# The second token tile routed first, row gathers from chunk 25, third tile's selections in the chunks, level exponentials in three parts

## The chip, the core and the metric

The kernel runs on one core of a Trainium2 chip. It is written in Bass: each engine has its own list of instructions, and the lists meet only at semaphores. PE is TensorE, ACT is ScalarE, DVE is VectorE, POOL is GpSimd and SP issues the panel DMAs. The metric is the device time in microseconds of one launch. 0.2% of it is 6.8 us.

## The reference

Two layers over 512 tokens of width 1024, batch 1. Each layer is a mixer (softmax attention with a forgetting gate over 8 heads, and a gated linear recurrence over 4 heads in chunks), a layer norm, and a feed forward part by retrieval of experts, with a gated side input:

```python
def peer_ffn(h, wq, keys, u, v):                  # for each block of 128 tokens
    q = (xb @ wq).reshape(128, 8, 2, 128)
    s = jnp.einsum('thpd,hpnd->thpn', q, keys)
    s1, i1 = lax.top_k(s[:, :, 0], 16);  s2, i2 = lax.top_k(s[:, :, 1], 16)
    top_s, pos = lax.top_k(s1[..., :, None] + s2[..., None, :], 16)   # of 256 pairs
    idx = take(i1[..., :, None] * 128 + i2[..., None, :], pos)        # of 16384 experts
    gate = jax.nn.softmax(top_s)
    act = jax.nn.gelu(einsum('thkd,td->thk', u[idx], xb), approximate=False)
    return einsum('thk,thkd->td', gate * act, v[idx])
```

```python
def hgrn2_chunkwise(q, k, log_f, v):              # the recurrence: decay between two tokens
    b = jnp.cumsum(lfc, axis=2)
    decay = jnp.exp(where(causal, b[t] - b[s], MASK))
    A = einsum('bhtk,bhsk,bhtsk->bhts', qc, kc, decay)
```

h is then normalised again with the sum of 2^0.5 h, the experts and sigmoid(h @ gate_w) * (p @ ple_w).

## The kernel before, in words

Each layer has these stages. (1) Projections of the mixer, panel by panel; a weight or an activation in float32 is split in a high and a low part, so a product is three matmuls. (2) The mixer's loop over 16 steps j: head j // 4 of the recurrence and token tile j % 4, beside two heads of the softmax attention with the same tile. For the recurrence, seven levels of differences of the running sum b are made by DVE (`exponents`, L1434 and L1435), exponentiated by ACT in place (`level_exps`, L917), and multiplied with keys and queries by DVE (`times_keys_queries`, L1446 and L1447), all of them one head ahead. DVE makes the low four levels of the next head in step 0 of a head and the high three in step 1; ACT exponentiates all seven at the end of step 1; DVE multiplies the low ones in step 2 and the high ones in step 3. ACT's softmax exponentials are L934. (3) The output projection, the norm, the queries and key scores, and the gate panels.

(4) The chunks of u. PE multiplies tokens 128 to 511 (tiles 1 to 3) with all 16384 rows of u, in 128 chunks of 128 experts; for each, SP loads a tile of u, ACT makes its high part (`split_u`, L1041), POOL its low part (L1239), in a ring of three. ACT splits chunk j + 3 once PE has finished chunk j, and applies Gelu to chunk j. Tile 0 goes another way: POOL gathers the 128 selected rows of u for each of its tokens (`gather_u`, L1220) in five buffers and DVE takes the products row by row (`dot`, L1694).

At the same time DVE selects experts. `key_tops` takes the 16 best keys of each half query (MAX8, FIND_INDEX8 and MATCH_REPLACE8, L1589 to L1596) in five parts for each quarter of a tile; `routing` (steps 5 to 18) adds pairs (L1608), selects 16 of them (L1618 to L1625), writes the shifted scores `gate_e` in step 8 (L1629), finds the experts head by head in steps 9 to 16 (L1634 to L1640), and in steps 17 and 18 writes either the indices `idx0` and gates of tile 0 (L1642) or the `table` of another tile (L1644 to L1656). ACT exponentiates `gate_e` at fixed places: once in the gate panels, and by `EXPONENTIALS` before chunks 14, 37 and 77. There is one `gate_e`, one `table` and one scratch `work`.

After chunks 22, 54 and 86 (`TURNS`) PE transposes the table of a tile (L836) and ACT copies it. From chunk 26 on, PE makes the gates of four tokens in each chunk as a product of two one-hot matrices (L846), which DVE makes (`one_hots`, L1684) and ACT weighs. After each one-hot pair DVE has an item from the remaining selections, and as many dots as the list `DOTS` says.

(5) The v stage: 128 products with rows of v, of w = gate x Gelu; tile 0's rows of v are gathered and added by DVE.

What sets the order is the code itself: each engine does its list in order and waits at the semaphores in it. Before the one-hots DVE's list is: key selections of tiles 0 and 1, routing of 0 (with the side input's eight pieces, `ple`), the rest of tile 1's keys, routing of 1, half of tile 2's keys, two dots. POOL waits at iteration 11 (`FIRST_GATHER`) for the indices of tile 0 and then issues gathers between its splits.

## Time and profile before

| | us |
|---|---|
| median of 3 runs | 3420.63 |
| lowest and highest | 3418.96, 3421.29 |
| the profiled execution | 3419.54 |
| its span, first to last instruction | 3417.7 |

| engine | busy us | share |
|---|---|---|
| PE | 3253.7 | 95% |
| DVE | 2574.4 | 75% |
| POOL | 2071.9 | 61% |
| ACT | 1386.1 | 41% |

The mean granted TensorE clock of the execution is 0.981 of full speed. In the first layer the mixer's loop lies at 206 to 310 us, the chunks of u at 544 to 1170, the v stage from there to about 1690. The second layer repeats it some 1686 us later. A granted clock of 1.00 in a window means 2.4 GHz all through it, and 0.5 means 1.2 GHz.

### The profile page before, as it was taken

The page shows a single profiled execution, that of the slowest core. Times are in us where ns is not written, and L with a number is a line of the kernel's source. Part 1 is how long each engine was busy: PE and PEld are TensorE (multiplying, and loading weights), DVE is VectorE, ACT ScalarE, POOL GpSimd, SP SyncE. Part 2 cuts the span into 40 slices and gives each one's busy share as a digit, 9 for nine tenths or more (in the row PEclk, how much of TensorE's full clock was granted, in tenths as well). Part 3 has the DMA queues.
Part 4 walks back from the last instruction along what each step waited for, and adds up shares of the span by engine and source line. Part 5 has one row for each costly group of instructions (what it writes and reads, how often), then busy time and mean ns, then how long its engine had stood idle before and what let it go on. Part 6 is the DMA issues. An engine that isn't in the chain of part 4 may idle for free. (4 is left out here: it accounts for less than half of the span.)

```text
span 3417.7 us, 47046 instructions
## 1 busy us (share of the span) xinstructions
PE 3253.7 (95%) x17370; PEld 2905.1 (85%) x17370; DVE 2574.4 (75%) x4646; ACT 1386.1 (41%) x2698; POOL 2071.9 (61%) x1388
## 2 busy tenths in 40 slices
PE   5999899899999999999989998999999999999996
PEld 4777689899999988888777776899999999888885
DVE  5965359996875588888877733699869666988887
ACT  1235013366666433333212431144666664333332
POOL 5921677666677755555479035766666776555552
PEclk9999899999999999999989998999999999999998
DMA  3310224578899999999723012256888999999994
GB/s 121 94 61 15 95 77 151 195 293 300 296 332 347 350 388 368 363 360 359 254 75 98 32 50 86 75 180 208 295 304 299 344 355 357 384 365 361 361 361 156
DMA packets 312676, 817.12 MB, mean 239 GB/s; under 512 B 22272, under 2 KB 119552, under 8 KB 309120
## 3 DMA queue, kind: packets, MB, share of 16 engines
q1 hardware_dynamic: 112256, 349.02, 29.5%
q0 software_dynamic: 73728, 268.47, 20.2%
q10 hardware_dynamic: 126464, 196.63, 16.5%
q8 instruction: 139, 2.28, 0.3%
q14 instruction: 89, 0.73, 0.1%
HBM read 712.84 MB, written 101.19 MB: 238 GB/s over the span
## 5 line engine op out<-in xcount | busy, mean ns | idle before, releaser
L1239 POOL TENSOR_TENSOR u_lo<-panel,u_hi 128x1024 fp32r<-128x1024 f32 x256 | 629.2, 2459 | 339.8 <-ACT u_hi L1041 335.7
L588 PE MATMUL ps<-hT_hi,u_lo 128*128 128x384 f32 x2048 | 704.6, 344 | 9.1 <-POOL u_lo L1239 9.1
L588 PE MATMUL ps<-hT_lo,u_hi 128*128 128x384 f32 x2048 | 688.1, 336 | 0.0
L588 PE MATMUL ps<-hT_hi,u_hi 128*128 128x384 f32 x2048 | 688.0, 336 | 0.0
L588 PE MATMUL ps<-v_hi,w_lo 128*128 128x512 f32 x1536 | 597.7, 389 | 0.1
L588 PE MATMUL ps<-v_hi,w_hi 128*128 128x512 f32 x1536 | 597.5, 389 | 0.0
L588 PE MATMUL ps<-v_lo,w_hi 128*128 128x512 f32 x1536 | 597.5, 389 | 0.0
L1191 POOL TENSOR_TENSOR ring_hi<-panel,cst 128x512 fp32r<-128x512 f32 x244 | 276.3, 1132 | 441.5 <-PE ps L568 266.0
L1256 POOL TENSOR_TENSOR v_lo<-panel,v_hi 128x1024 fp32r<-128x1024 f32 x128 | 313.4, 2449 | 377.7 <-ACT v_hi L1103 377.6
L1103 ACT CAST v_hi<-panel 128x1024 fp32r<-128x1024 f32 x256 | 269.5, 1053 | 636.3 <-PE ps L588 624.8
L1041 ACT CAST u_hi<-panel 128x1024 fp32r<-128x1024 f32 x256 | 268.2, 1048 | 446.2 <-PE ps L588 441.0
L1761 DVE TENSOR_TENSOR w_lo<-arena,w_hi 128x384 fp32r<-128x384 f32 x256 | 341.2, 1333 | 123.6 <-ACT w_hi L1123 105.4
L1684 DVE TENSOR_TENSOR arena<-ps,arena 128x512 f32<-128x512 f32 x384 | 247.1, 685 | 215.8 <-PE ps L846 208.7
L588 PEld LDWEIGHTS ps<-hT_hi,u_lo 128*128 128x128 f32 x2048 | 388.3, 190 | 9.8 <-POOL u_lo L1239 9.8
L588 PEld LDWEIGHTS ps<-hT_lo,u_hi 128*128 128x128 f32 x2048 | 388.2, 190 | 0.1
L588 PEld LDWEIGHTS ps<-hT_hi,u_hi 128*128 128x128 f32 x2048 | 387.0, 189 | 0.0
L1193 POOL TENSOR_TENSOR ring_lo<-panel,ring_hi 128x512 fp32r<-128x512 f32 x244 | 339.3, 1391 | 19.1
L588 PEld LDWEIGHTS ps<-v_hi,w_lo 128*128 128x128 f32 x1536 | 288.3, 188 | 60.5 <-issue 0.7
L588 PEld LDWEIGHTS ps<-v_lo,w_hi 128*128 128x128 f32 x1536 | 288.3, 188 | 59.8
L588 PEld LDWEIGHTS ps<-v_hi,w_hi 128*128 128x128 f32 x1536 | 288.3, 188 | 59.7
L1778 DVE SCALAR_TENSOR_TENSOR ps<-rows_mem,arena,ps 128x1024 f32<-128x1024 f32 x256 | 327.8, 1280 | 0.7
L1220 POOL DMA_INDIRECT rows_mem<-in_v_rows,arena x256 | 272.7, 1065 | 59.3 <-issue 47.9
(260 smaller groups left out, 5733.0 us busy)
## 6 DMA issues: line engine op xcount, KB each, us to landing
panel<-in_u SPq DMA_DIRECT2D x256, 512.0 KB
panel<-in_v SPq DMA_DIRECT2D x256, 512.0 KB
gate_scratch<-arena ACTq DMA_DIRECT2D x24, 2048.0 KB
act_scratch<-arena ACTq DMA_DIRECT2D x124, 384.0 KB
arena<-act_scratch ACTq DMA_DIRECT2D x62, 768.0 KB
arena<-gate_scratch ACTq DMA_DIRECT2D x62, 768.0 KB
panel<-in_w_in SPq DMA_DIRECT2D x28, 1024.0 KB, 5.2
panel<-in_wq SPq DMA_DIRECT2D x16, 1024.0 KB, 5.1
```

Source lines behind the costliest of these rows:

```text
L588: mm = nc.tensor.matmul(o, lhs[a], rhs[b_], start=(start and n == 0), stop=(stop and n == 2))
L1041: pr.mark(nc.scalar.copy(u_hi[:, j % URING].rearrange("p c n -> p (c n)"), u_tile(j)), u_hi_ready)
L1103: pr.mark(nc.scalar.copy(v_hi[:, j % VRING], v_tile(j)), v_hi_ready)
L1191: nc.gpsimd.tensor_tensor(r_hi[:, at], src, zeros, ALU.subtract).then_inc(ring_hi_ready.sem, 1)
L1193: nc.gpsimd.tensor_tensor(r_lo[:, at], src, r_hi[:, at].bitcast(F32), ALU.subtract).then_inc(ring_lo_ready.sem, 1)
L1220: pr.mark(nc.gpsimd.indirect_dma_start(out=dst, out_offset=None, in_=rows, in_offset=bass.IndirectOffsetOnAxis(ap=idx0[:, s:s + 1], axis=0 ...
L1239: pr.mark(nc.gpsimd.tensor_tensor(u_lo[:, j % URING].rearrange("p c n -> p (c n)"), u_tile(j), u_hi[:, j % URING].rearrange("p c n -> p (c ...
L1256: pr.mark(nc.gpsimd.tensor_tensor(v_lo[:, j % VRING], v_tile(j), v_hi[:, j % VRING].bitcast(F32), ALU.subtract), v_lo_odd)
L1684: last = nc.vector.tensor_tensor(hot[:, k % 2], iota_ps.rearrange("p (o n) -> p o n", o=1) .to_broadcast([P, CHUNK, NK]), places.to_broadc ...
L1761: pr.mark(nc.vector.tensor_tensor(w_lo[:, j % GROUP], wact(j // GROUP)[:, j % GROUP], w_hi[:, j % GROUP].bitcast(F32), ALU.subtract), w_lo ...
L1778: pr.mark(nc.vector.scalar_tensor_tensor(out=acc0, in0=v_rows_in[s % VBUF], scalar=wgt0[:, s:s + 1], in1=acc0, op0=ALU.mult, op1=ALU.add), ...
```

## The change

Of tiles 0 and 1 the second is now routed first. Its table is ready before tile 0's indices, and the first gather moves from iteration 11 to 25. The list before the one-hots no longer has the key selections of tile 2, which go into chunks 26 to 35 (two parts each), nor the early dots; tile 2's routing goes to chunks 36 to 49, dots begin at chunk 30 and are doubled in every second chunk from 80 on. ACT's exponential of tile 2 moves from chunk 37 to 41. In the mixer a head's level exponentials are done level by level, two, three and two of them in steps 1, 2 and 3, each right after a softmax exponential; the two semaphores count twice per head.

```diff
--- before.py
+++ after.py
@@ -31,12 +31,12 @@
 NG = DT // CHUNK
 FIRST_CHUNK = 26
 TURNS = {FIRST_CHUNK - 4: 1, FIRST_CHUNK + 28: 2, FIRST_CHUNK + 60: 3}
-EARLY_DOTS = 2
 LATE_DOTS = 6
-DOTS = [EARLY_DOTS]
+DOTS = [0]
 for chunk_ in range(NK - FIRST_CHUNK):
-    DOTS.append(min(DOTS[-1] + 1 + (chunk_ >= 58 and chunk_ % 2 == 0), SLOTS - LATE_DOTS))
-FIRST_GATHER = 11
+    DOTS.append(min(DOTS[-1] + (chunk_ >= 4) + (chunk_ >= 54 and chunk_ % 2 == 0), SLOTS - LATE_DOTS))
+FIRST_GATHER = 25
+ROUTED_AT = (1, 0, 2, 3)
 ADDED = [max(0, (tile_ - LATE_DOTS) * SLOTS // (NK - 1 - LATE_DOTS)) for tile_ in range(NK)]
 UBUF, VBUF = 5, 8
 URING, VRING = 3, 4
@@ -227,6 +227,9 @@
         def zed(hd, lev):
 
             return [piece[:, k, :] for piece in zed_pieces(hd) for k in range(piece.shape[1])][lev - 1]
+
+        LOW, HIGH = range(1, 5), range(5, LEVELS)
+        EXP_LEVELS = {1: (1, 2), 2: (3, 4, 5), 3: (6, 7)}
 
         ple_rows = rows_mem[:, 5:7, :]
         pT_rows = rows_mem[:, 7, :].rearrange("p (c t) -> p c t", t=T)
@@ -330,8 +333,8 @@
         pv_done = sig("pv_done", NS)
         fox_out = sig("fox_out", NS)
         NH = HH * NT
-        lev_ready = sig("lev_ready", HH)
-        lev_exp = sig("lev_exp", HH)
+        lev_ready = sig("lev_ready", 2 * HH)
+        lev_exp = sig("lev_exp", 2 * HH)
         z_ready = sig("z_ready", HH)
         rinv_ready = sig("rinv_ready", NS)
         gains_read = sig("gains_read", 1)
@@ -910,14 +913,18 @@
                                                     scale=-1.0, bias=b[:, hd, (i + 1) * P - 1:(i + 1) * P])
                 pr.mark(last, d_exp)
 
-                def level_exps(hd):
-
-                    act.wait_ge(lev_ready.sem, layer * lev_ready.per_layer + hd + 1)
-                    for piece in zed_pieces(hd):
-                        last = nc.scalar.activation(piece, piece, ACT.Exp)
-                    pr.mark(last, lev_exp)
-
-                level_exps(0)
+                def level_exps(hd, levels):
+
+                    act.wait_ge(lev_ready.sem, layer * lev_ready.per_layer + 2 * hd + (1 if levels[-1] in LOW else 2))
+                    for lev in levels:
+                        last = nc.scalar.activation(zed(hd, lev), zed(hd, lev), ACT.Exp)
+                        if lev in (LOW[-1], HIGH[-1]):
+                            pr.mark(last, lev_exp)
+
+                act.wait_ge(lev_ready.sem, layer * lev_ready.per_layer + 2)
+                for piece in zed_pieces(0):
+                    last = nc.scalar.activation(piece, piece, ACT.Exp)
+                pr.mark(last, lev_exp, 2)
                 act.wait_ge(hdec_ready.sem, layer * hdec_ready.per_layer + 1)
                 for k, dst in enumerate((fqT, fkT)):
                     for m in range(4):
@@ -975,6 +982,8 @@
                         fox_copy(2 * j - 2)
                     if j < NH:
                         fox_exps(2 * j)
+                        if j % NT in EXP_LEVELS and j // NT + 1 < HH:
+                            level_exps(j // NT + 1, EXP_LEVELS[j % NT])
                     if j >= 1:
                         fox_scaled(2 * j - 2)
                         fox_copy(2 * j - 1)
@@ -985,8 +994,6 @@
                             decay_copy(j - 1)
                         hg_copy(j - 1)
                         fox_scaled(2 * j - 1)
-                    if j % NT == 1 and j // NT + 1 < HH:
-                        level_exps(j // NT + 1)
 
                 act.wait_ge(fox_out.sem, layer * fox_out.per_layer + NS)
                 for i in range(NT):
@@ -1122,7 +1129,7 @@
                         act.wait_ge(y_done.sem, layer * y_done.per_layer + j - GROUP + 1)
                     pr.mark(nc.scalar.copy(w_hi[:, g], wact(n)[:, g]), w_hi_ready)
 
-                EXPONENTIALS = {14: 1, FIRST_CHUNK + 11: 2, FIRST_CHUNK + 51: 3}
+                EXPONENTIALS = {14: 1, FIRST_CHUNK + 15: 2, FIRST_CHUNK + 51: 3}
                 for j in range(2, URING):
                     split_u(j)
                 for j in range(NK):
@@ -1433,12 +1440,11 @@
                         mid = bb[:, :, 0, m - 1:m].to_broadcast([P, T // (2 * m), m])
                         nc.vector.tensor_tensor(dd[:, :, 0, :], mid, bb[:, :, 0, :], ALU.subtract)
                         last = nc.vector.tensor_tensor(dd[:, :, 1, :], bb[:, :, 1, :], mid, ALU.subtract)
-                    if levels[-1] == LEVELS - 1:
-                        pr.mark(last, lev_ready)
+                    pr.mark(last, lev_ready)
 
                 def times_keys_queries(hd, levels):
 
-                    dve.wait_ge(lev_exp.sem, layer * lev_exp.per_layer + hd + 1)
+                    dve.wait_ge(lev_exp.sem, layer * lev_exp.per_layer + 2 * hd + (1 if levels[-1] in LOW else 2))
                     for lev in levels:
                         m = 2 ** (lev - 1)
                         zz, kk, qq = (x_.rearrange("p (g a m) -> p g a m", a=2, m=m)
@@ -1447,8 +1453,6 @@
                         last = nc.vector.tensor_tensor(zz[:, :, 1, :], zz[:, :, 1, :], qq[:, :, 1, :], ALU.mult)
                     if levels[-1] == LEVELS - 1:
                         pr.mark(last, z_ready)
-
-                LOW, HIGH = range(1, 5), range(5, LEVELS)
 
                 dve.wait_ge(hdec_ready.sem, layer * hdec_ready.per_layer + 1)
 
@@ -1649,7 +1653,7 @@
                             dve.wait_ge(table_turned.sem, layer * table_turned.per_layer + i - 1)
                         step(nc.vector.tensor_copy(table[:, 0:2, :], exp_u[:]))
                     if k == 18:
-                        dve.wait_ge(sel_exp.sem, layer * sel_exp.per_layer + i + 1)
+                        dve.wait_ge(sel_exp.sem, layer * sel_exp.per_layer + ROUTED_AT[i] + 1)
                         step(nc.vector.tensor_reduce(gsum[:, 0, :], gate_e[:], AX_X, ALU.add))
                         step(nc.vector.reciprocal(gsum[:, 1, :], gsum[:, 0, :]))
                         to = gate0.rearrange("p (h k) -> p h k", k=TOPK) if i == 0 else gate
@@ -1698,36 +1702,31 @@
                 queries(0)
                 queries(1)
                 for q in range(NT):
-                    for i in range(2 if q < 3 else 1):
+                    for i in (0, 1) if q < 3 else (1,):
                         for part_ in range(5):
                             key_tops(i, q, part_)
                     if q + 2 < NT:
                         queries(q + 2)
                 for k in range(5, 19):
-                    routing(0, k)
+                    routing(1, k)
                     if k in (7, 8):
                         for g in range(2 * k - 14, 2 * k - 12):
                             ple(g)
                     if 13 <= k < 17:
                         ple(k - 9)
                 for part_ in range(5):
-                    key_tops(1, 3, part_)
+                    key_tops(0, 3, part_)
                 for k in range(5, 19):
-                    routing(1, k)
-                for q in range(2):
-                    for part_ in range(5):
-                        key_tops(2, q, part_)
-                for s in range(EARLY_DOTS):
-                    dot(s)
+                    routing(0, k)
 
                 dve.wait_ge(iota_ready.sem, layer * iota_ready.per_layer + 1)
                 for k in range(NG):
                     one_hots(k)
-                    if k < 5:
+                    if k < 10:
                         for part_ in (2 * k, 2 * k + 1):
-                            key_tops(2, 2 + part_ // 5, part_ % 5)
-                    if 6 <= k < 20:
-                        routing(2, k - 1)
+                            key_tops(2, part_ // 5, part_ % 5)
+                    if 10 <= k < 24:
+                        routing(2, k - 5)
                     if 27 <= k < 47:
                         key_tops(3, (k - 27) // 5, (k - 27) % 5)
                     if 46 <= k < 60:
```

On DVE, first layer, this is what stands where the first of two routings ends: before, tile 0 with its indices (`arena<-expert` is `idx0`) and then tile 1's last keys,

```order
L1669 TENSOR_TENSOR lng<-lng,ng 128x512
L1673 SCALAR_TENSOR_TENSOR h<-h,lng 128x512
L1642 TENSOR_SCALAR arena<-expert 128x128
L1653 TENSOR_REDUCE gsum<-gate_e 128x8
L1654 RECIPROCAL gsum<-gsum 128x8
L1656 TENSOR_TENSOR arena<-gate_e,gsum 128x128
L1589 MAX arena<-arena 128x8 x4
```

and after, tile 1 with its table, and then tile 0's last keys.

```order
L1673 TENSOR_TENSOR lng<-lng,ng 128x512
L1677 SCALAR_TENSOR_TENSOR h<-h,lng 128x512
L1648 CAST work<-expert 128x128
L1649 TENSOR_SCALAR work<-work 128x128
L1650 TENSOR_SCALAR work<-work 128x128
L1654 CAST table<-work 128x256
L1657 TENSOR_REDUCE gsum<-gate_e 128x8
L1658 RECIPROCAL gsum<-gsum 128x8
L1660 TENSOR_TENSOR table<-gate_e,gsum 128x128
L1593 MAX arena<-arena 128x8 x4
```

The table and its three additional casts now stand ahead of the second selection; the index instruction has gone to its end.

On DVE again, the end of the second routing and what follows it up to the first one-hots (`arena<-ps,arena 128x512`). Before:

```order
L1646 TENSOR_SCALAR work<-work 128x128
L1650 CAST table<-work 128x256
L1653 TENSOR_REDUCE gsum<-gate_e 128x8
L1654 RECIPROCAL gsum<-gsum 128x8
L1656 TENSOR_TENSOR table<-gate_e,gsum 128x128
```

with twelve rows of key selections behind it, and then

```order
L1694 ISA state,arena<-arena,ps 128x1024
L1694 ISA arena 128x1
L1694 ISA state,arena<-lng,ps 128x1024
L1694 ISA arena 128x1
L1684 TENSOR_TENSOR arena<-ps,arena 128x512 x2
L1589 MAX arena<-arena 128x8 x4
```

After:

```order
L1646 TENSOR_SCALAR arena<-expert 128x128
L1657 TENSOR_REDUCE gsum<-gate_e 128x8
L1658 RECIPROCAL gsum<-gsum 128x8
L1660 TENSOR_TENSOR arena<-gate_e,gsum 128x128
L1688 TENSOR_TENSOR arena<-ps,arena 128x512 x2
L1593 MAX arena<-arena 128x8 x4
L1595 MAX_INDEX work<-arena 128x8 x4
L1688 TENSOR_TENSOR arena<-ps,arena 128x512 x2
L1597 MATCH_REPLACE arena<-arena 128x128 x4
L1593 MAX arena<-arena 128x8 x4
```

The one-hots follow the routing at once, and the keys stand between them.

On ACT, in the mixer's loop, the step in which the level exponentials (`lng`, `pTs` and `arena` of 512, 1024 or 2048 columns) of a head stood. Before:

```order
L934 ACTIVATE work,psum_p<-ps,nmax 128x256
L951 ACTIVATE arena<-ps,rinv 128x64
L944 COPY work<-ps 128x128
L934 ACTIVATE work,psum_p<-ps,nmax 128x256
L961 COPY kdT<-ps 128x128
L968 COPY arena<-ps 128x128
L970 ACTIVATE rows_mem,ssq<-arena 128x128
L951 ACTIVATE arena<-ps,rinv 128x64
L917 ACTIVATE lng<-lng 128x2048
L917 ACTIVATE pTs<-pTs 128x1024
L917 ACTIVATE arena<-arena 128x512
L944 COPY work<-ps 128x256
```

After, the same step and the start of the next:

```order
L941 ACTIVATE work,psum_p<-ps,nmax 128x256
L920 ACTIVATE lng<-lng 128x512 x2
L958 ACTIVATE arena<-ps,rinv 128x64
L951 COPY work<-ps 128x128
L941 ACTIVATE work,psum_p<-ps,nmax 128x256
L968 COPY kdT<-ps 128x128
L975 COPY arena<-ps 128x128
L977 ACTIVATE rows_mem,ssq<-arena 128x128
L958 ACTIVATE arena<-ps,rinv 128x64
L951 COPY work<-ps 128x256
L941 ACTIVATE work,psum_p<-ps,nmax 128x384
L920 ACTIVATE lng<-lng 128x512 x2
```

The first two levels have moved ahead of a scaled copy (`arena<-ps,rinv`), and the others have left this step.

## Rows read from the trace of the kernel before

**Rows 1.** Page, busy time: engine, us (share of the span) xinstructions.

```profile
PE 3253.7 (95%) x17370; PEld 2905.1 (85%) x17370; DVE 2574.4 (75%) x4646; ACT 1386.1 (41%) x2698; POOL 2071.9 (61%) x1388
```

**Rows 2.** Who waited for whom, 538 to 680 us: total, times, longest.

```profile
ACT gate_e L1134 <- DVE gate_e L1629: 9.9, 1, 9.9
...
PE ps L836 <- DVE table L1656: 5.6, 1, 5.6
...
PE ps L588 <- POOL u_lo L1239: 4.7, 1, 4.7
```

**Rows 3.** The same view, 2220 to 2370 us, second layer.

```profile
PE ps L836 <- DVE table L1656: 5.5, 1, 5.5
```

**Rows 4.** Busy us (xinstructions) by engine in stretches; granted clock, DMA share, GB/s.

```profile
620.14:626.50 6.36, 6.36 (x26) 6.36 (x27) 6.26 (x4) 1.66 (x3) 6.14 (x2) 0.68 0.70 225
626.50:630.66 4.16, 4.16 (x26) 4.16 (x25) 4.06 (x4) 1.44 (x2) 2.77 (x1) 1.00 0.68 226
...
652.86:660.15 7.29, 7.29 (x29) 7.29 (x30) 7.05 (x44) 0.48 (x2) 0.00 (x0) 0.62 0.15 58
```

**Rows 5.** Timeline of ACT: start us, us, instruction [idle before <-releaser].

```profile
615.98 0.31 ACT L1134 ACTIVATE gate_e<-gate_e 128x128 f32<-128x128 f32 x1 [9.86 <-DVE gate_e L1629]
```

**Rows 6.** Timeline of DVE, 586 to 653 us.

```profile
587.92 0.69 DVE L1669 TENSOR_TENSOR lng<-lng,ng 128x512 f32<-128x512 f32 x1
...
595.62 1.90 DVE L1596 CAST kdT<-work 128x64 f32<-128x64 uint32 x1
...
598.03 3.16 DVE L1608 TENSOR_TENSOR work<-kdT 128x128 f32<-128x128 f32 x1
...
615.66 0.29 DVE L1629 TENSOR_TENSOR gate_e<-sel_s 128x128 f32<-128x128 f32 x1
...
652.51 0.29 DVE L1656 TENSOR_TENSOR table<-gate_e,gsum 128x128 f32<-128x128 f32 x1
```

**Rows 7.** Timeline of POOL, 583 to 592 us.

```profile
583.35 2.67 POOL L1239 TENSOR_TENSOR u_lo<-panel,u_hi 128x1024 fp32r<-128x1024 f32 x1 [1.77 <-ACT u_hi L1041]
590.40 1.09 POOL L1220 DMA_INDIRECT arena<-in_u_rows,arena  x1 [4.38 <-DVE arena L1642]
```

**Rows 8.** Busy us by engine, four heads of layer one, then of two.

```profile
212.43:224.89 12.46, 10.85 (x79) 8.60 (x79) 10.65 (x41) 9.00 (x26) 0.00 (x0) 0.86 0.01 2
236.89:251.77 14.88, 12.93 (x98) 11.10 (x96) 10.79 (x41) 9.47 (x27) 0.00 (x0) 0.89 0.00 0
263.84:278.67 14.83, 12.97 (x98) 11.06 (x96) 10.80 (x41) 9.43 (x27) 0.00 (x0) 0.88 0.01 1
290.72:302.56 11.84, 11.58 (x98) 9.60 (x97) 6.29 (x27) 6.04 (x24) 0.00 (x0) 1.00 0.01 2
1898.80:1912.52 13.72, 10.72 (x78) 8.65 (x78) 10.62 (x41) 9.00 (x26) 0.00 (x0) 0.88 0.00 1
1924.59:1938.23 13.64, 11.62 (x99) 9.62 (x97) 10.70 (x41) 9.20 (x27) 0.00 (x0) 1.00 0.01 2
1950.23:1965.07 14.84, 12.98 (x98) 11.14 (x96) 10.80 (x41) 9.44 (x27) 0.00 (x0) 0.89 0.00 1
1977.12:1988.68 11.56, 11.31 (x98) 9.52 (x97) 6.29 (x27) 6.03 (x24) 0.00 (x0) 1.00 0.00 0
```

**Rows 9.** Timeline of ACT in the mixer, heads two and four.

```profile
241.76 1.91 ACT L917 ACTIVATE lng<-lng 128x2048 f32<-128x2048 f32 x1 [1.27 <-DVE arena L1435]
...
244.53 0.61 ACT L917 ACTIVATE arena<-arena 128x512 f32<-128x512 f32 x1
...
298.31 0.31 ACT L951 ACTIVATE arena<-ps,rinv 128x64 f32<-128x64 f32 x1 [1.54 <-PE ps L671]
```

**Rows 10.** Page, costliest groups: line engine op xcount | busy, mean ns | idle before, releaser.

```profile
L1684 DVE TENSOR_TENSOR arena<-ps,arena 128x512 f32<-128x512 f32 x384 | 247.1, 685 | 215.8 <-PE ps L846 208.7
```

**Rows 11.** Timeline of DVE at the end of the chunks.

```profile
1159.64 1.22 DVE L1694 CUSTOM_DVE_ANT_0 state<-lng,ps 128x1024 bf16<-128x1024 f32 x1 [3.52 <-DMA lng<-in_u_rows,arena]
...
1172.74 1.23 DVE L1768 TENSOR_TENSOR v_lo<-panel,v_hi 128x1024 fp32r<-128x1024 f32 x1 [11.87 <-ACT v_hi L1103]
```


## The prediction

> **What bounds the kernel now.** I read the page first. TensorE (PE) is busy 95% of the span, every other engine 75% or less [rows 1], so a shorter time has to come out of the few places where PE stands still or runs at the lower clock. The view of who waited for whom, cut to the first 30 chunks of u, names two such places in each layer: PE waits 4.7 us for a low part of u made by GpSimd (hole A), and 5.6 us for the table of the second tile before it can transpose it (hole B) [rows 2]; in layer two the latter is 5.5 us [rows 3]. The windows show what follows each hole: the 24 products of a chunk take 4.16 us at clock 1.00, but the chunk after hole A takes 6.36 us at a granted clock of 0.68, and the stretch after hole B (three transposes and a chunk) 7.29 us at 0.62; below 1.00 part of the stretch ran at 1.2 in place of 2.4 GHz [rows 4]. So a hole costs its own length plus 6.36 - 4.16 = 2.2 us. The timelines give their causes. Hole A: ScalarE (ACT) stood 9.86 us at the exponential of chunk 14 until DVE had selected the other tile (615.66), and the u copies for GpSimd stood behind it [rows 5, 6]. Hole B: DVE has the table ready at 652.51 + 0.29 = 652.8, while chunk 22 is over at about 647 [rows 2, 6]. Last I read the mixer by heads: from the second to the fourth pair of each head (the stretches run from one softmax exponential to another) heads one to three take 12.46 to 14.88 us, and head four, which has no level exponentials, 11.84 and 11.56 [rows 8].
>
> **The change part by part.**
>
> *Second tile first.* The table is now made by the selection that used to be tile 0's, which ended about 590 (GpSimd, which had stood 4.38 us for its indices, issued the first gather at 590.40 [rows 7]). The transposes at about 647 no longer wait. Gone are 5.6 us and the 2.2 us of low clock: 7.8 us per layer. What is late next is the first one-hot, needed by PE after chunk 26. DVE is through with tile 0 at about the old 652.8, then makes the one-hots at 0.69 us each [rows 10], so they stand by 655; PE, without hole B, ends chunk 26 at 647 + 0.8 + 4 x 4.16 = 664. Nine us are left. Bounds of this term: 5.6 (if the low clock comes anyway) to 7.8.
>
> *Gathers from chunk 25.* GpSimd waits for indices at iteration 25 instead of 11. They are ready at about 651 (the old table at 652.5, less three casts). The low part of chunk 26 is then issued by 653 and done 2.67 us later [rows 7], before 656; PE asks for it at 660. No cost, 4 us of cover, and beyond it one for one.
>
> *Hole A.* ACT still waits at chunk 14 for the second selection. That one now stands behind the table's three additional casts (about 0.25 us each with their waits, 0.9 in all; the nearest row is the 0.29 us of L1656 [rows 6]). Against that stands what DVE loses to GpSimd: L1596 took 1.90 us and L1608 3.16, and two more L1608 were like it, while their like take 0.2; four such stalls are 10.4 us between 590 and 615. Each of them ended when a low part of u ended on GpSimd. In that stretch GpSimd was catching up with five splits after its wait for the indices [rows 7]. Now it doesn't stop, so its splits fall every 4.16 us from 583.35: at 587.5, 591.7, 595.8, 600.0 and 604.1. Laid over DVE's list they meet L1669 (which ran free at 587.92 and now ends near 590.5, +1.9), one cast of the table (+2.5), L1596 (+1.5) and one L1608 (+2.4): 8.3 in place of 10.4. Sum: -10.4 + 8.3 + 0.9 = -1.2 us for the selection and for hole A. Which of them meet depends on tenths of a us, so the bounds are one meeting more (+2.8 - 1.2 = 1.6 us slower) and hole A wholly gone with its low clock (4.7 + 2.2 = 6.9 us faster); I take 1.2 faster, the value of the laid-out list.
>
> The Trainium skill, "SBUF — State Buffer", section "SBUF: two separate sides", has the pair of ports as an exclusive lock: a DVE operation with two SBUF inputs, or in a two-port mode, and one of GpSimd that reads SBUF block each other for the whole instruction. By that rule the stalls of [rows 6] depend on phase alone and moving a split moves a stall, as the trace agrees (3.16 us for a 128x128 add). Were there no such rule, the additional casts alone would count, and hole A would grow by 0.9 rather than shrink by 1.2: 4.2 us later over both layers.
>
> *Third tile's selections and the row products in the chunks.* Two key selections (10 parts, 1.1 us each) and the early dots leave the stretch before the one-hots and enter chunks 26 to 35, and the third tile's routing moves four chunks on. DVE waited 208.7 us for PE before one-hots over the two layers [rows 10], so it has room on average; a chunk with products lasts 5.05 us, and one-hots, two parts and a dot make 1.3 + 2.2 + 1.2 = 4.7. Routing chunks come to about 5.4 and eat 0.4 us each of a lead of some 4 us, as they did before. The third routing gets two additional dots of 1.22 us [rows 11], inside the lead. Cost 0, and up to 2 us per layer if a lead runs out.
>
> *End of the chunks.* Nine dots instead of five are left after the last one-hots. They ended at 1160.86, and DVE then stood 11.87 us for the first v [rows 11]. The last gather ahead of it is now issued two or three iterations later, so the last dot ends near 1170 against 1172.7. Cost 0, but that cover is thin.
>
> *Level exponentials spread.* Before, one lump of 3.3 to 3.4 us per head (1.91 for 2048 columns down to 0.61 for 512 [rows 9]) stood ahead of the next softmax exponential. Now seven of 512 columns, about 1.1, 1.6 and 1.1 us, go in after the softmax exponentials of three pairs, where ACT is idle anyway: 1.54 us in head four [rows 9]. The lump is worth, over heads one to three, 42.17 us less 3 x 11.84 = 6.65 in layer one and 42.20 - 3 x 11.56 = 7.52 in layer two [rows 8]. All of it can't come, since DVE also has the level differences to make there (10.7 us busy against 6.29). The least with that load is head one's 12.46 [rows 8], 86% of it DVE. I take 12.46 for all three: 42.2 - 37.4 = 4.8 us per layer. Bounds: nothing (the new exponentials wait for their differences or push the copies), and 7.
>
> **Sum.** 7.8 + 1.2 + 4.8 = 13.8 us per layer, 27.6 for two. The profiled execution took 3419.5 us (span 3417.7); 3391.9. The median of the runs is 1.1 above it: 3393.
>
> **The rivals.**
>
> *R1, hole A goes too.* Two of the meetings miss: DVE selects by 612 or earlier, PE finds its u, the clock stays up. For it: GpSimd no longer catches up. Against: the layout above. 5.7 us per layer more: 3382.
>
> *R2, only half comes.* The mixer keeps its heads, because PE is busy 11.58 of 11.84 us even without the lump and DVE adds its own [rows 8]: 9.0 per layer, 3403. With the one more meeting at hole A, 6.2 per layer, 3408.
>
> *R3, the wait moves on.* GpSimd's wait for indices at iteration 25 or the first one-hots are late by more than their cover, and hole B comes back there. It needs tile 0's selections 4 to 9 us later than laid out. Then 6.0 per layer stay: 3409; if nothing comes in the mixer either, 3418, no change.
>
> *R4, slower: the start of the v stage.* Each dot left over waits for its own gather: 3.52 idle and 1.22 busy [rows 11] make 4.7. Nine in a row from 1146 end at 1189, 16.5 us after the first v could be taken, in both layers 33 us: 3426 with the gains above. It decides where the leftover dots aren't finished by 1172.7. Against it: the gathers are issued ahead, five buffers deep, so not each dot waits.
>
> **Chances.** Forecast 0.50, R1 0.17, R2 0.23, R3 0.05, R4 0.05. The forecast's own range is 3387 to 3400. The range 3379 to 3408 takes in R1 and R2 and leaves out R3, R4 and the ends. A measurement of this kernel tells from no change what is over 0.2% (6.8 us): faster 0.92 (forecast, R1, R2 and most of R3), within 0.2% 0.04, slower 0.04.
>
> **What would show it.** PE's wait for the table before its transposes gone in both layers, and no low clock there; GpSimd's first gather issued near 651, with no wait of PE behind it; ACT's wait at chunk 14 still there, 8 to 9 us, with PE's hole at 3 to 4; pair stretches of heads one to three near 12.5; DVE still idle before the first v. I am wrong on the order if a hole of PE stands near chunk 25 or at the first v, on the mixer if its heads stay above 13.5, on hole A if it isn't within 2 to 6.5 us.

## The result, and the profile after

The changed kernel takes 3407.48 us in the median of 7 runs (3405.3 to 3411.06), beside 3420.3 (3418.96 to 3421.66) for the kernel before: a ratio of 0.9964 with a 95% interval of 0.9955 to 0.9973. It is faster by 12.8 us where 27 were forecast. The profiled execution took 3406.51 us (span 3404.7, mean granted clock 0.986). The page's busy line, beside [rows 1]:

```profile
PE 3242.5 (95%) x17370; PEld 2892.2 (85%) x17370; DVE 2584.0 (76%) x4646; ACT 1386.8 (41%) x2726; POOL 2068.0 (61%) x1388
```

To find the places I took the start of the Gelu of each chunk of u, of the softmax exponentials and of the v stage's first splits in both timelines and subtracted. What each stretch gained against the kernel before, us, a minus for a loss:

| stretch | layer one | layer two | forecast |
|---|---|---|---|
| ahead of the mixer's loop | +0.7 | 0 | 0 |
| the mixer's loop | +5.2 | +4.7 | +4.8 |
| from there to chunk 0 | +1.1 | -0.5 | 0 |
| chunks 0 to 20 (hole A) | +1.8 | +1.7 | +1.2 |
| chunks 22 to 24 (hole B) | +8.3 | +8.4 | +7.8 |
| chunks 24 to 40 | +0.4 | +0.3 | 0 |
| chunks 40 to 46 | -1.0 | -1.0 | 0 |
| chunks 46 to 80 | -0.2 | 0 | 0 |
| chunks 80 to 90 | -4.4 | -4.4 | 0 |
| last chunks and the start of the v stage | -5.4 | -2.7 | 0 |
| sum | +6.5 | +6.5 | +13.8 |

The three terms that were priced as gains came, with 15.3 and 14.8 us per layer. It lost 10.8 and 8.1 in three places priced at nothing.

**What came.** Who waited for whom in the changed kernel, 538 to 680 us:

```profile
ACT gate_e L1141 <- DVE gate_e L1633: 8.4, 1, 8.4
...
PE ps L591 <- POOL u_lo L1246: 3.2, 1, 3.2
POOL arena L1227 <- DVE arena L1646: 1.0, 1, 1.0
```

The table's row of [rows 2] is absent, hole A's went from 4.7 to 3.2 and ACT's from 9.9 to 8.4, and GpSimd waits only 1.0 us for its indices. The windows around hole A (us, busy PE, PEld, DVE, ACT, POOL, then granted clock, DMA share, GB/s):

```profile
612.00:614.00 2.00, 2.00 (x8) 2.00 (x7) 1.97 (x2) 1.44 (x2) 2.00 (x1) 0.50 0.28 68
614.00:616.00 2.00, 2.00 (x9) 2.00 (x9) 1.97 (x2) 0.00 (x0) 2.00 (x2) 0.65 0.94 357
616.00:618.00 2.00, 2.00 (x13) 2.00 (x12) 1.97 (x2) 0.32 (x1) 1.76 (x1) 1.00 0.77 298
```

PE stood still until 611.6, ran 8 and 9 products in 2 us instead of 13, and is back at 1.00 after 616: the low level is there as in [rows 4], some 3.4 us long. Ahead of it, between 580 and 600 us, DVE has the four held operations that the prediction had laid out: a product of the side input (2.53 us), a cast of the table (2.37), the cast L1600 (1.92) and one addition L1612 (2.38), some 7.9 us longer in all than the same operations take elsewhere in this trace, where 8.3 were forecast. The mixer's four heads in layer one, beside [rows 8]:

```profile
211.70:225.02 13.32, 11.06 (x82) 9.27 (x83) 10.55 (x41) 8.52 (x30) 0.00 (x0) 0.87 0.01 2
236.59:248.82 12.23, 11.63 (x99) 9.62 (x97) 10.69 (x41) 8.51 (x29) 0.00 (x0) 1.00 0.00 1
260.82:273.06 12.24, 11.64 (x99) 9.62 (x97) 10.69 (x41) 8.52 (x30) 0.00 (x0) 1.00 0.00 1
285.05:296.62 11.57, 11.32 (x98) 9.52 (x97) 6.28 (x27) 6.03 (x24) 0.00 (x0) 1.00 0.01 2
```

Heads two and three went from 14.88 and 14.83 to 12.2, with the clock at 1.00 where it was 0.89. Head one got longer, 13.32 after 12.46. In layer two heads one to three take 13.3, 12.2 and 12.2 us.

**What was lost in chunks 80 to 90.** This is where DVE finds the experts of tile 3, and where it has two dots in every second chunk. The waits at 920 to 970 us:

```profile
ACT arena L1098 <- DVE arena L1688: 10.7, 4, 4.0
...
POOL ng L1227 <- DVE arena L1698: 5.1, 2, 3.4
...
PE ps L849 <- ACT arena L1098: 3.6, 3, 1.8
POOL arena L1227 <- DVE arena L1698: 3.4, 1, 3.4
```

PE waits for one-hots that ACT weighs late because DVE made them late. In the timelines, POOL's first and then DVE's (L1642 is an addition of the routing, called so below):

```profile
942.18 0.95 POOL L1227 DMA_INDIRECT ng<-in_u_rows,arena  x1 [3.40 <-DVE arena L1698]
943.44 0.94 POOL L1227 DMA_INDIRECT pTs<-in_u_rows,arena  x1 [0.31 <-DVE arena L1698]
944.40 2.38 POOL L1246 TENSOR_TENSOR u_lo<-panel,u_hi 128x1024 fp32r<-128x1024 f32 x1
950.19 0.95 POOL L1227 DMA_INDIRECT arena<-in_u_rows,arena  x1 [3.41 <-DVE arena L1698]
951.16 2.36 POOL L1246 TENSOR_TENSOR u_lo<-panel,u_hi 128x1024 fp32r<-128x1024 f32 x1
```

```profile
936.73 2.89 DVE L1642 TENSOR_TENSOR work<-work 128x800 f32<-128x800 f32 x1
...
945.30 2.33 DVE L1642 TENSOR_TENSOR work<-work 128x800 f32<-128x800 f32 x1
...
951.04 2.58 DVE L1648 CAST work<-expert 128x128 uint32<-128x128 f32 x1
```

Before, the same addition took 0.99 us all eight times in this routing. Here two take 2.89 and 2.33. The split at 944.40 ends at 946.78, the addition begun at 945.30 ends at 947.63: it was held until the split was through, then needed its 0.9. GpSimd is at that place because it waited 3.4 us for a dot before it could gather.

**What was lost at the start of the v stage.** DVE's timeline:

```profile
1156.11 1.22 DVE L1698 CUSTOM_DVE_ANT_0 state<-ng,ps 128x1024 bf16<-128x1024 f32 x1 [8.43 <-DMA ng<-in_u_rows,arena]
...
1160.30 1.22 DVE L1698 CUSTOM_DVE_ANT_0 state<-pTs,ps 128x1024 bf16<-128x1024 f32 x1 [2.95 <-DMA pTs<-in_u_rows,arena]
...
1165.28 1.22 DVE L1698 CUSTOM_DVE_ANT_0 state<-lng,ps 128x1024 bf16<-128x1024 f32 x1 [0.86 <-DMA lng<-in_u_rows,arena]
1166.42 0.08 DVE L1698 DVE_READ_ACCUMULATOR2_ANT arena<- 128x1 f32 x1
1166.42 1.22 DVE L1767 TENSOR_TENSOR v_lo<-panel,v_hi 128x1024 fp32r<-128x1024 f32 x1
1167.56 3.69 DVE L1755 TENSOR_TENSOR arena<-arena 128x384 f32<-128x384 f32 x2
1171.17 0.54 DVE L1760 TENSOR_TENSOR w_lo<-arena,w_hi 128x384 fp32r<-128x384 f32 x1
```

The first v_lo no longer has the 11.87 us of idle time of [rows 11] ahead of it. Its input, though, was ready at 1160.8 (ACT's split):

```profile
1159.71 1.05 ACT L1110 CAST v_hi<-panel 128x1024 fp32r<-128x1024 f32 x1 [2.72 <-PE ps L591]
```

So v_lo is 5.7 us late and w_lo behind it, which two more held operations (3.69 us for two products) delay, and PE stands, in the timeline of PE:

```profile
1171.98 0.76 PE L591 MATMUL ps<-v_hi,w_lo 128*128 128x512 f32 x1 [3.98 <-DVE w_lo L1760]
```

After it the clock is 0.60 for 4 us. In layer two the same wait was 2.73 us and the clock stayed at 1.00 behind it, which is why that layer lost 2.7 us and not 5.4.

### The profile page after: what moved, and what is told of

It is laid out like the page before. It is cut to its first block and busy times, and to the rows that moved or that the text cites. A ratio compares the mean times of both kernels' runs of the same rounds, so it can differ in the third digit from the quotient of the medians.

```text
span 3404.7 us, 47078 instructions
## 1 busy us (share of the span) xinstructions
PE 3242.5 (95%) x17370; PEld 2892.2 (85%) x17370; DVE 2584.0 (76%) x4646; ACT 1386.8 (41%) x2726; POOL 2068.0 (61%) x1388
## 6 DMA issues: line engine op xcount, KB each, us to landing
arena<-gate_scratch ACTq DMA_DIRECT2D x62, 768.0 KB, 14.3
```

## The experiments

Each is compared with the kernel before, run beside it on the same chip; that one's median was 3419.95 to 3421.35 us in these comparisons, so medians of two experiments can be off against each other by up to 1.4 us. "Additions held" are those of the eight experts' additions (L1642) of chunks 70 to 90 that took over 1.5 us; "stretch" is the time of those 20 chunks in layer one, 101.7 us before and 106.2 after the change.

**Spread alone.** The kernel before with only the mixer's part of the diff.

> The kernel before with the level exponentials alone spread over steps 1 to 3. Theory (the spread is worth what the traces show between the first and last softmax exponential of a layer, 5.2 and 4.7 us, and little more, as nothing behind it waits on anything else): 3409 to 3411, 10 us faster than before. Rival (most of the 12.8 us measured is this edit, and the routing edits gave nothing): 3407 to 3408.

Measured: 3410.27 us (3408.14 to 3410.77), ratio 0.9970 [0.9959, 0.9982]. The mixer gained 5.2 us in layer one and 3.4 in layer two, and nothing moved from there to the end. Holes A and B stand as they were. In its waits, 538 to 680 us:

```profile
PE ps L839 <- DVE table L1660: 5.5, 1, 5.5
...
PE ps L591 <- POOL u_lo L1246: 4.7, 1, 4.7
```

So the mixer's term is 8.6 to 10 us of the program by itself, and the rest of the change, with 10 us of holes gone per layer, adds only about 3 us to it (3410.27 - 3407.48 = 2.8).

**Dots doubled from chunk 84 instead of 80.**

```diff
-    DOTS.append(min(DOTS[-1] + (chunk_ >= 4) + (chunk_ >= 54 and chunk_ % 2 == 0), SLOTS - LATE_DOTS))
+    DOTS.append(min(DOTS[-1] + (chunk_ >= 4) + (chunk_ >= 58 and chunk_ % 2 == 0), SLOTS - LATE_DOTS))
```

> The changed kernel with the doubled dots begun at chunk 84 instead of 80 (the list's 58 instead of 54), so two dots fewer stand in the third routing. Theory (those two dots make DVE late there, GpSimd's gathers then wait for dots, and its splits meet DVE's additions; 4.4 us per layer between chunks 80 and 90 of u): that loss falls to under 1.5 us, while two more dots are left at the end of the chunks and cost 2 to 5 us per layer more there; in all 3402 to 3410. Rival (the loss comes from the routing's own place or from running ahead of DMA): chunks 80 to 90 still lose 3 us or more.

Measured: 3409.7 us (3407.45 to 3411.6), 0.9971 [0.9961, 0.9981]. The loss of chunks 80 to 90 is gone (none of eight additions held, stretch 101.7), and the loss at the v stage grew to 8.8 and 9.5 us, with eleven dots instead of nine left after the last one-hots. That is 3.4 and 6.8 more than in the changed kernel, in layer two beyond the 2 to 5 that were expected. The two losses are ends of one lever: dots that aren't done in the third routing are done in front of the v stage.

The waits of the whole execution:

```profile
PE ps L591 <- DVE w_lo L1760: 14.1, 2, 7.2
```

**Dots doubled in chunks 52 to 71 and from 86.** There DVE has neither routing nor much else.

```diff
-    DOTS.append(min(DOTS[-1] + (chunk_ >= 4) + (chunk_ >= 54 and chunk_ % 2 == 0), SLOTS - LATE_DOTS))
+    DOTS.append(min(DOTS[-1] + (chunk_ >= 4) + ((26 <= chunk_ < 46 or chunk_ >= 60) and chunk_ % 2 == 0), SLOTS - LATE_DOTS))
```

> The changed kernel with the doubled dots taken from chunks 80 to 85 and put at every second chunk from 52 to 71, where DVE only selects keys, and again from 86. Theory (what the change loses behind chunk 26 are the dots' places alone): the 4.4 us per layer at chunks 80 to 90 and most of the 5.4 and 2.7 us at the start of the v stage come back, 3390 to 3395. Rival (the v stage's start waits for something else, or the losses belong to the routing): 3400 or more.

Measured: 3393.64 us (3390.89 to 3397.47), 0.9921 [0.9904, 0.9937]. Both losses are gone, two dots are left after the one-hots, and no product at the start of the v stage waits for w_lo. The 1.0 us of chunks 40 to 46 stays. With the two bad places out, the time comes down by 14 us.

**Gathers one iteration later.** This separates two reasons for the loss at 80 to 90: DVE's load, which this leaves alone, and GpSimd's waiting for dots.

```diff
-                    while sent < min(j + 1 - FIRST_GATHER if sent < UBUF else SLOTS, UBUF + (DOTS[j - 1 - FIRST_CHUNK] if j > FIRST_CHUNK else 0),
+                    while sent < min(j + 1 - FIRST_GATHER if sent < UBUF else SLOTS, UBUF + (DOTS[j - 2 - FIRST_CHUNK] if j > FIRST_CHUNK + 1 else 0),
```

> The changed kernel with every gather of u rows issued one iteration of GpSimd later, the dots unchanged. Theory (at the third routing GpSimd stands for a dot and so starts its split right behind it, on top of DVE's additions of two SBUF operands, which then take 2.1 to 2.9 in place of 1.0 us): GpSimd no longer waits for dots there, the additions stay near 1.0 and the loss at chunks 80 to 90 falls from 4.4 to 2 us or less; the start of the v stage loses up to 3 us per layer more. Rival (the two dots alone, 2.4 us, and no meeting of the engines make the loss): additions and loss unchanged within 1 us.

Measured: 3409.79 us (3408.68 to 3411.23), 0.9968 [0.9956, 0.9981]. The loss at 80 to 90 fell from 4.4 to 1.4 us, one addition of eight is held and the gathers wait 0.4 us for dots there in all (12.8 us in ten waits in the changed kernel); stretch 103.1. The v stage lost 8.1 and 8.2, since the last rows come later still; in layer two that is 5.5 more than in the changed kernel, where up to 3 were expected. So about 3 of the 4.4 us hang on when GpSimd works and not on how much DVE has to do.

**First gather from iteration 17, in the kernel before.** Only `FIRST_GATHER = 11` became 17. It tests whether GpSimd catching up is what delays the selection behind hole A.

> The kernel before with one number changed: the first gather of u rows at iteration 17 of GpSimd instead of 11, behind hole A. Theory (hole A shrank from 4.7 to 3.2 us because GpSimd no longer stops for the indices and then catches up on top of DVE's additions): the same kernel shows it alone, DVE's selection is ready 1 to 2 us earlier after the start of the chunks, PE's wait for the low part of u falls from 4.7 to about 3.2 us in both layers, and 1.5 to 3.5 us per layer come with the clock: 3413 to 3417. Rival (the hole shrank because of the order of the tiles, or by chance of phase): hole A stays within 0.5 us of 4.7, 3420.

Measured: 3413.3 us (3411.09 to 3416.52), 0.9976 [0.9967, 0.9986]. The waits at 538 to 680 us:

```profile
PE ps L836 <- DVE table L1656: 8.5, 1, 8.5
...
ACT gate_e L1134 <- DVE gate_e L1629: 5.7, 1, 5.7
```

ACT's wait fell from 9.9 to 5.7 us and PE's hole A from 4.7 to 0.5, with no low clock behind it, worth 5.9 us by chunk 20; hole B took 2.8 back (8.5 us for the table instead of 5.6). The reason given for hole A is shown by this, and its effect is larger than I had expected.

**The second selection's exponential before chunk 19 instead of 14**, on top of the dots in the middle. It is the one at which ACT waits in hole A.

```diff
-                EXPONENTIALS = {14: 1, FIRST_CHUNK + 15: 2, FIRST_CHUNK + 51: 3}
+                EXPONENTIALS = {19: 1, FIRST_CHUNK + 15: 2, FIRST_CHUNK + 51: 3}
```

> The kernel dots_in_the_middle, and ACT's exponential of the second routing before chunk 19 instead of chunk 14. Theory (hole A is only ACT's wait for that selection in front of the u copies; by chunk 19 the selection is 20 us old): hole A and its low clock are gone, 4 to 5.5 us per layer, 3383 to 3387. Rival (GpSimd or DVE is late there in any case, and PE's wait moves a few chunks on): under 3 us in all.

Measured: 3380.07 us (3379.43 to 3381.02), 0.9880 [0.9863, 0.9896]: the fastest kernel of this study. Around the old hole:

```profile
608.00:620.00 12.00, 12.00 (x71) 12.00 (x70) 11.65 (x12) 5.72 (x8) 7.57 (x4) 1.00 0.52 173
```

PE is busy all 12 us at clock 1.00. Chunks 12 to 20 gained 6.8 us against the kernel before: the 4.7 of the hole and 2.1 of the low clock, which goes with it. The time is 3 us below what was expected: in dots_in_the_middle hole A still cost 6.1 us per layer, 3.2 of standstill and the rest low clock, and not 4 to 5.5.

**Half of tile 2's keys back ahead of the one-hots**, on top of the dots in the middle.

```diff
+                for q in range(2):
+                    for part_ in range(5):
+                        key_tops(2, q, part_)
...
-                    if k < 10:
+                    if k < 5:
                         for part_ in (2 * k, 2 * k + 1):
-                            key_tops(2, part_ // 5, part_ % 5)
+                            key_tops(2, 2 + part_ // 5, part_ % 5)
```

> The kernel dots_in_the_middle with half of the third tile's key selections back ahead of the first one-hots. Theory (DVE ends the second routing near 647 in this kernel's time, the first one-hots would be ready by 659 instead of 649, PE asks for them near 660 and ACT weighs them about 2 us before that): PE has a wait of 0 to 2 us at chunk 26, so this part of the change is worth 0 to 4 us in all; the first tile order alone removes hole B. Rival (the selections' move is what removed hole B): PE waits over 4 us at chunk 26 and the kernel is 10 us or more slower than dots_in_the_middle.

Measured: 3401.65 us (3396.69 to 3404.59), 0.9945 [0.9928, 0.9961]. In the profiled run hole B is gone as in the changed kernel (+8.3 us) and 2.5 us per layer are lost right behind it, at the first one-hots, a little more than the 0 to 2 that were expected:

```profile
PE ps L849 <- ACT arena L1098: 2.2, 1, 2.2
```

So the order of the tiles removes the hole, and moving the keys keeps the next wait away. The medians differ by 8.0 us and this place accounts for 5. The two profiled executions can't show the other 3: this kernel's was the fastest of its four and that of dots_in_the_middle the slowest of its four, 3396.69 and 3397.47 us, and each kernel's executions lie 6.6 to 7.9 us apart.

**All places at once**: exponential_19, with no dots in chunks 40 to 45 and more of them in 50 to 71.

```diff
-    DOTS.append(min(DOTS[-1] + (chunk_ >= 4) + ((26 <= chunk_ < 46 or chunk_ >= 60) and chunk_ % 2 == 0), SLOTS - LATE_DOTS))
+    DOTS.append(min(DOTS[-1] + (chunk_ >= 4 and not 14 <= chunk_ < 20) + (24 <= chunk_ < 46 and (chunk_ % 2 == 0 or chunk_ % 4 == 1)) + (chunk_ >= 60 and chunk_ % 2 == 0), SLOTS - LATE_DOTS))
```

> The kernel exponential_19 with no dot in the six chunks 40 to 45, where the third tile's experts are found, and six more dots in chunks 50 to 71. Theory (the 1.0 us per layer that chunks 40 to 46 lose are dots in the routing as well): that loss goes, 1 to 2 us in all below exponential_19. Rival (it is the routing alone): no difference, or 1 us slower from dots that wait for their rows in chunks 50 to 71.

Measured: 3411.3 us (3409.26 to 3413.97), 0.9969 [0.9959, 0.9979], 31 us slower than exponential_19 instead of a little faster. Chunks 76 to 90 lost 15 us per layer: all eight additions are held, and the stretch takes 116.7 us. The group of additions in that kernel, chunks 70 to 90 (busy us, mean ns | idle before), and waits at 900 to 985 us:

```profile
L1642 DVE TENSOR_TENSOR work<-work 128x800 f32<-128x800 f32 x8 | 18.8, 2344 | 0.3
```

```profile
ACT arena L1098 <- DVE arena L1688: 27.7, 10, 3.6
...
PE ps L849 <- ACT arena L1098: 11.8, 9, 1.5
```

The timelines of POOL, then of DVE, show the pattern that repeats:

```profile
930.69 0.95 POOL L1227 DMA_INDIRECT arena<-in_u_rows,arena  x1 [3.42 <-DVE arena L1698]
931.66 2.37 POOL L1246 TENSOR_TENSOR u_lo<-panel,u_hi 128x1024 fp32r<-128x1024 f32 x1
937.45 0.95 POOL L1227 DMA_INDIRECT lng<-in_u_rows,arena  x1 [3.41 <-DVE arena L1698]
938.42 2.37 POOL L1246 TENSOR_TENSOR u_lo<-panel,u_hi 128x1024 fp32r<-128x1024 f32 x1
```

```profile
932.55 2.34 DVE L1642 TENSOR_TENSOR work<-work 128x800 f32<-128x800 f32 x1
...
939.31 2.34 DVE L1642 TENSOR_TENSOR work<-work 128x800 f32<-128x800 f32 x1
```

The gather waits for a dot, the split follows it at once and meets the addition, the addition ends late, so does the next dot, and the next gather waits again. A chunk takes 6.76 us instead of 5.05 for as long as the routing has additions. The expectation missed: it had counted DVE's work and no meetings. What starts the pattern in this kernel I read only from the trace, and no run tests it: DVE's dots had waited 15.1 us for rows in chunks 50 to 70 (2.9 in exponential_19), and it entered this routing late. Chunks 40 to 46 lost their 1.0 us here too, without a single dot in them, so the dots aren't its cause.

**Tile 2's exponential before chunk 42 instead of 41**, on top of exponential_19 (`FIRST_CHUNK + 15` became `+ 16`).

> exponential_19 with one more place changed: ACT's exponential of tile 2 stands before chunk 42 instead of 41. In exponential_19 and in the changed kernel PE loses 1.0 us per layer between chunks 40 and 46 against the kernel before, with one wait of 0.75 us of the table product L849 for ACT's weighing, in chunk 41. Theory A (ACT's list): in chunk 41 ACT has the two table loads (2 x 1.28 us), the issue of the activations' store, and, only in every eighth chunk, the copy L1089 and the issue of the gates' store ahead of the weighing, about 1.0 us more than where the kernel before had this exponential (chunk 37). Moved to chunk 42, which has neither store, the wait of 0.75 us is gone, the loss falls from 1.0 to 0.4 us or less per layer, and the whole gets 1.2 to 2 us shorter: profiled span about 3376. Theory B (DVE's selections and row products fill the chunks of the second selection, 5.41 us of DVE per chunk): the place of the exponential doesn't matter, the loss stays 1.0 us per layer and the time is that of exponential_19 (3380).

Measured: 3380.92 us (3377.26 to 3383.78), 0.9881 [0.9865, 0.9898]. PE's wait there fell from 0.75 to 0.3 us and the loss of chunks 40 to 46 from 1.0 to 0.6 per layer:

```profile
PE ps L849 <- ACT arena L1098: 0.3, 1, 0.3
```

ACT's list is thus a part of that loss, 0.4 of 1.0 us; the rest is open. The time didn't follow: these 0.8 us over two layers are less than what the profiled runs of the two kernels differ by in the mixer and the v stage, where nothing was changed.

## Why the prediction was off

Right were the terms of gain. *Hole B*: 7.8 forecast, 8.3 and 8.4 measured, the table ready and no low clock. *Gathers from chunk 25*: no cost, and PE doesn't wait; the 1.0 us on GpSimd is inside the cover. *Hole A*: 1.2 forecast, 1.8 and 1.7 measured, with ACT at 8.4 and PE at 3.2 us, where 8 to 9 and 3 to 4 stood. The four meetings came as laid out, and the reason, DVE held while GpSimd splits, was borne out by gathers_from_17. The wait alone gave 1.5 us; what the clock adds is luck: with the same wait of 3.2 us, chunks 12 to 20 gained 0.7 in dots_in_the_middle and 3.4 in layer one of dots_from_58. *The spread exponentials*: 4.8 forecast, 5.2 and 4.7 measured. That the two agree so well is in part luck too. I took 12.46 us for heads one to three; heads two and three took 12.2 in both layers of all nine kernels that have this mixer, but head one took 11.8 (at a granted clock of 1.00) to 14.5 us (at 0.77), and the whole loop gained 3.4 to 6.6 us per layer, 5.0 in the mean. In gathers_from_17, which has the old mixer, head one took 15.2 in layer one in place of 12.46, so the row that I built on scatters as well. R1 needed two meetings fewer and didn't come; R2 had no place, as the mixer brought its whole. The measured 3407.48 us lies near R2's 3408 and just inside the wide range, which ended at 3408, but by losses that R2 doesn't name: that is no merit of the range.

Wrong were the two terms set to nothing. Over both layers they cost 18.9 us; the priced terms came out 2.5 above the forecast and small shifts gave 1.8, which leaves the 14.6 us by which the sum missed (27.6 - 13.0).

*"Third tile's selections and the row products in the chunks": cost 0, up to 2.* Measured 1.0 and 4.4 us per layer, in chunks 40 to 46 and 80 to 90. I counted DVE's busy time, two additional dots of 1.22, against a lead of 4 us. What I left out is the queue that the dots feed: with two dots in a chunk GpSimd has two gathers to issue that wait for them (3.4 us), so its split slides onto the routing's own SBUF operations. I had used that very mechanism for hole A, in the paragraph above, and not asked it here. The held operations add 1.90 + 1.34 us for two additions and about 2.4 and 1.8 for a cast and the table's product (2.58 and 2.09, where 0.2 and 0.29 stood), 7.4 us, which is more than the lead. Moving the dots away took the 4.4 us back (dots_from_58), and removing GpSimd's wait took 3.0 of them (gathers_one_later); the 1.4 left there come with one meeting, an addition of 3.22 us, and what of them is DVE's own load was not separated.

The Trainium skill, "SBUF — State Buffer", section "SBUF: two separate sides", says that the pair of ports shared by DVE and GpSimd is an exclusive lock, held by whoever starts first for its whole instruction. The trace agrees: additions of 0.99 us take 2.33 to 2.89 and end 0.9 us after GpSimd's split; and where an addition is recorded first (931.32, 0.99 us), the split at 931.33 takes 3.24 in place of 2.4. One row doesn't fit "whoever starts first": the cast at 951.04 is recorded 0.12 us ahead of the split at 951.16 and yet ended with it. In these rows each meeting costs up to one split of 2.4 us, and what no busy share shows is how many there will be: of the eight additions of this routing none is held in dots_in_the_middle, two in the changed kernel, eight in all_places.

*"End of the chunks": cost 0.* Measured 5.4 and 2.7 us. The first v was ready at 1160.8 us, 11.9 ahead of the 1172.7 of [rows 11], because PE was so much further on. GpSimd issues its gathers between its splits, so the dots move along with PE: in spread_alone the first v was ready 6.0 us earlier than before and the last dot ahead of it ended 7.1 us earlier. Put on the old trace's dates, the last dot ended at 1166.5 + 11.9 = 1178.4. I had forecast 1170, against a cover of 2.7 us; it came 8.4 us later than that. Its gather, before and after, in the timelines of POOL:

```profile
1152.66 0.95 POOL L1220 DMA_INDIRECT lng<-in_u_rows,arena  x1
...
1155.06 0.95 POOL L1227 DMA_INDIRECT lng<-in_u_rows,arena  x1
```

1155.06 + 11.9 is 14.3 us after 1152.66, which is three iterations (2 x 5.05 + 4.16). I had written "two or three iterations later", and the 9 us from 1160.86 to 1170 are two (5.05 + 4.16). The rows then took 10.2 us from the gather to the dot (1155.06 to 1165.28) in place of 7.0 (1152.66 to 1159.64). So a third iteration of some 5 us and 3.2 us more for the rows used up the cover of 2.7 and left v_lo 5.7 us late. This is the mechanism of R4, to which I gave 0.05, at a third of its price: six of the nine dots left waited for their rows, 20 us in all (3.62, 2.42, 8.43, 2.95, 1.67 and 0.86), where R4 had 3.52 for each of the nine. dots_in_the_middle, with two dots left, lost nothing there.

Open are 0.6 us per layer of chunks 40 to 46, and what starts the pattern of all_places.

## What to carry to other kernels

Price moved work by the queues it feeds as well as by its busy time; a producer that waits for the moved work shifts everything behind it, which here cost more than the work. Where work is pushed to the end, find what it hangs on (here the gather and its rows, not the product), date that for the worst case that you have written down, and compare it with the deadline on one time axis; a cover of 2.7 us doesn't hold against an iteration of 5. And don't count on the clock behind a short standstill: take it from several executions or leave it in the bounds. Exponentials, gathers and spare products had free slots some chunks away, and placing them there (3380 us) was worth twice the reordering alone.

## What the runs showed of the hardware beside this

The holding of DVE by GpSimd is stable where the two wait for each other. In all_places the same meeting came back every 6.76 us, with 2.34 us for the addition and 3.41 for the gather's wait each time, and cost 15 us per layer; in exponential_19, whose list of dots differs a little in chunks 40 to 71, none of the eight additions of that routing was held.

The same standstill cost quite different lengths of low clock. In the kernel before, with 4.7 us of standstill, the products of a chunk took 6.36 us in place of 4.16 behind it [rows 4], and without a hole (exponential_19) the clock stayed at 1.00. But PE stood the same 3.2 us for the same wait in the changed kernel, in dots_in_the_middle and in dots_from_58; these are the first 6 us behind it in layer one, in this order:

```profile
611.63:617.63 6.00, 6.00 (x25) 6.00 (x26) 5.90 (x4) 1.66 (x3) 6.00 (x2) 0.72 0.66 239
...
614.45:620.45 6.00, 6.00 (x19) 6.00 (x20) 5.90 (x4) 1.66 (x3) 6.00 (x2) 0.52 0.69 236
...
612.54:618.54 6.00, 6.00 (x34) 6.00 (x35) 5.90 (x4) 3.11 (x5) 6.00 (x2) 1.00 0.72 238
```

PE made 25, 19 and 34 products in that time. The kernels are the same up to there, so this is scatter between executions, worth up to 2.7 us at one hole (chunks 12 to 20 gained 0.7 to 3.4 us).

Near the end of the chunks the rows for a dot came late: the gather begun at 1145.85 released its dot at 1156.11, 10.3 us later, while the DMA engines were busy all the time. The window of the changed kernel in which DVE did next to nothing else:

```profile
1145.00:1156.00 11.00, 11.00 (x65) 11.00 (x64) 1.23 (x2) 3.62 (x6) 9.26 (x7) 1.00 1.00 367
```

The dots left for this stretch come at the pace of the rows and not of DVE (1.23 us busy of 11).
